# Gate and up projections as seven products of 2x2 blocks instead of eight

## Chip, cores and metric

The kernel runs on one core of a Trainium2 chip. The metric is device time in microseconds (us) of one execution of the whole program. Five engines work side by side, each with its own program in order: TensorE (PE in the profile: matmuls; PEld is its weight load), VectorE (DVE), ScalarE (ACT), GpSimd (POOL) and SyncE (SP), which issues the DMAs. They meet only at semaphores.

## The reference

Two layers of a sequence model over 528 positions (512 tokens and 16 leading ones) with 1024 channels. The change touches only the feed-forward part of the first layer, where the 512 token positions count:

```python
h2 = rmsnorm(h_res, norm2_w[l])
gu = h2 @ w_gate_up[l]
h_res = h_res + (jax.nn.silu(gu[..., :D_FF]) * gu[..., D_FF:]) @ w_down[l]
```

D_MODEL is 1024 and D_FF is 2816, so `w_gate_up` is 1024 x 5632: a gate half and an up half of 22 tiles of 128 columns each, every tile with 8 blocks of 128 x 128 along the 1024 input channels. The rest (gated delta rule, short convolutions, the second layer's convolution, pooling and recurrence) is the same in both kernels.

## The kernel before

**Number form.** Every large product is done in three passes to keep float32 quality. A float32 matrix w is held as w_hi (rounded to the float32 form that TensorE takes at full rate, `fp32r` in the rows) and w_lo = w - w_hi; the product is w_hi x r_hi + w_hi x r_lo + w_lo x r_hi.

**Weights.** They lie in HBM as a stream of units of 128 x 1024 float32 (512 KB): eight 128 x 128 blocks of one output tile. `RAW = 4` units are in flight. For unit u SyncE issues the DMA into `w_raw` once TensorE is through with unit u - 4 (`load_unit`, L1524 in the profile), ScalarE makes w_hi (`round_unit`, L417), GpSimd makes w_lo (`split_unit`, L423), and TensorE multiplies (`gemm`, L435). Activations lie transposed, channels on the partitions and tokens along the free dimension, so one matmul has a 128 x 128 block as its stationary side and 512 columns as its moving side.

**The stage around the change.** The output projection of the mixer ("out", 8 units) ends in the residual x. While it runs, VectorE adds the residual (L2540), ScalarE makes `h_hi` = round(x times norm weight) (L2157), VectorE `h_lo` (L2543); sums of squares (L2160, L2549) are gathered, and the factor of the norm is applied only behind the matmuls, because it is one number per token: it arrives as a 128 x 512 row through L1600, L1606 and L2166. Then follows "gu": for each j of `FT = 22`, one unit for the gate tile and one for the up tile, 8 blocks x 3 passes each, so 48 matmuls of 512 columns per j, into one PSUM bank for gate and one for up. The four banks allow two j in flight. Behind each j VectorE multiplies gate by the norm factor (L2559), ScalarE applies Silu (L2173), VectorE multiplies up by the factor (L2561) and gate by up (L2566), ScalarE rounds the result to `y_hi` (L2176) and GpSimd makes `y_lo` (L2869). "down" (24 units) then takes y_hi and y_lo.

**What sets the order.** Nothing is scheduled automatically: each engine's program is written out by hand, and an engine that waits holds up all behind it in its own program. In "gu" GpSimd has per j two `split_unit` and one y_lo, ScalarE two `round_unit`, Silu and y_hi, VectorE the three products named.

## Time and profile before

| what | value |
|---|---|
| device time, median of 3 runs (lowest to highest) | 1650.74 us (1649.98 to 1651.9) |
| span of the profiled execution | 1648.4 us |
| PE busy | 1622.5 us (98%), 9465 matmuls |
| DVE busy | 822.6 us (50%) |
| ACT busy | 699.7 us (42%) |
| POOL busy | 904.8 us (55%) |
| chain that ended last, PE's share | 88% |

The span of the profiled execution lies 2.3 us under the median of the timed runs. The busy time of PE is that of pipelined matmuls whose records overlap (a 512-column matmul has a record of 389 ns and the next one starts 227 ns behind it), so the step from one start to the next is what counts. Busy shares of the other engines are shares of the whole program; the stage that the change touches lies between 739 and 980 us.

### The profile page before, as it was taken

How to read it: one execution, taken by the hardware profiler on the slowest of the kernel's cores; microseconds unless marked ns; L12 is line 12 of the kernel's file. 1: busy time of each engine (PE TensorE's matmuls, PEld its weight loads, DVE VectorE, ACT ScalarE, POOL GpSimd, SP SyncE). 2: the span in 40 equal slices, each digit the busy share in tenths (PEclk: the TensorE clock that was granted, in tenths of full speed). 3: DMA queues.
4: the chain of work that ended last, by engine and by line, in shares of the span. 5: the costliest groups of instructions: out<-in, count | busy, mean ns of one | idle time of the engine just before them, and what ended most of it. 6: DMA issues, size and time to landing. Idle time of an engine off the chain costs nothing.

```text
span 1648.4 us, 23603 instructions
## 1 busy us (share of the span) xinstructions
PE 1622.5 (98%) x9465; PEld 1396.5 (85%) x9465; DVE 822.6 (50%) x1329; ACT 699.7 (42%) x1048; POOL 904.8 (55%) x515
## 2 busy tenths in 40 slices
PE   7999989999999999999999999999999999999998
PEld 7999988899998888888888888888888888888887
DVE  7778955735343001131212122128999972457744
ACT  6666554333233222243223333236543553366652
POOL 3455645333446445545555554458978665456661
PEclk9999989999999999999999999999999999999999
DMA  5586388564323243332233333333332422333332
GB/s 205 156 262 188 89 259 266 148 197 151 127 73 101 89 144 100 102 98 94 91 101 95 97 102 102 103 102 93 99 101 91 128 90 90 93 100 102 102 100 80
DMA packets 122357, 202.47 MB, mean 123 GB/s; under 512 B 32624, under 2 KB 73736, under 8 KB 122248
## 3 DMA queue, kind: packets, MB, share of 16 engines
q1 hardware_dynamic: 119912, 197.46, 38.4%
q10 hardware_dynamic: 2336, 3.51, 0.6%
q8 instruction: 75, 1.23, 0.3%
q14 instruction: 34, 0.28, 0.1%
HBM read 170.97 MB, written 29.97 MB: 122 GB/s over the span
## 4 chain that ended last, share of the span: by engine, by line
PE 88%; DVE 8%; ACT 1%; issue 1%; POOL 1%; DMA 0%; SPq 0%; DVEq 0%; ACTq 0%
PE ps L435 76%; PE ps L1928 3%; DVE cacc L2424 3%; DVE inv L667 1%; DVE prd L664 1%; PE ps L975 1%; PE ps L989 1%; PE ps L983 1%; PE ps L996 1%; PE ps L1000 1%; POOL hp L2790 1%; PE ps L942 1%; PE ps L961 1%; DMA x_in<-in_x 0%; PE ps L1898 0%
## 5 line engine op out<-in xcount | busy, mean ns | idle before, releaser
L423 POOL TENSOR_TENSOR w_lo<-w_raw,w_hi 128x1024 fp32r<-128x1024 f32 x264 | 633.5, 2408 | 422.9 <-ACT w_hi L417 410.5
L435 PE MATMUL ps<-hp,w_hi 128*128 128x512 f32 (+2 forms) x2432 | 595.0, 344 | 0.0
L435 PEld LDWEIGHTS ps<-hp,w_hi 128*128 128x128 f32 x2432 | 402.0, 189 | 53.3 <-issue 2.1
L435 PE MATMUL ps<-hp,w_lo 128*128 128x512 f32 (+2 forms) x1216 | 370.6, 342 | 0.0
L417 ACT ACTIVATE w_hi<-w_raw 128x1024 fp32r<-128x1024 f32 x264 | 277.2, 1053 | 136.7 <-DMA w_raw<-in_w 129.0
L435 PEld LDWEIGHTS ps<-hp,w_lo 128*128 128x128 f32 x1216 | 210.9, 189 | 26.2
L435 PE MATMUL ps<-n_hi,w_hi 128*128 128x512 f32 x464 | 180.7, 389 | 0.0
L435 PE MATMUL ps<-n_hi,w_lo 128*128 128x512 f32 x464 | 180.5, 389 | 0.0
L435 PE MATMUL ps<-n_lo,w_hi 128*128 128x512 f32 x464 | 180.5, 389 | 0.0
L1358 DVE SCALAR_TENSOR_TENSOR ps<-u_in,par,ps 128x511 f32<-128x511 f32 (+14 forms) x210 | 154.6, 739 | 6.5
L435 PEld LDWEIGHTS ps<-n_hi,w_lo 128*128 128x128 f32 x464 | 87.1, 188 | 18.2
L435 PEld LDWEIGHTS ps<-n_hi,w_hi 128*128 128x128 f32 x464 | 87.1, 188 | 18.1
L435 PEld LDWEIGHTS ps<-n_lo,w_hi 128*128 128x128 f32 x464 | 87.1, 188 | 18.0
L2424 DVE SCALAR_TENSOR_TENSOR cacc<-ps,par,cacc 128x528 f32<-128x528 f32 x96 | 73.5, 767 | 23.5 <-ACT cacc L1981 20.9
L2869 POOL TENSOR_TENSOR y_lo<-tmp,y_hi 128x512 fp32r<-128x512 f32 x22 | 28.5, 1294 | 100.9 <-ACT y_hi L2176 100.9
L2173 ACT ACTIVATE tmp<-tmp 128x512 f32<-128x512 f32 x22 | 13.9, 632 | 144.1 <-DVE tmp L2559 144.0
L435 PE MATMUL ps<-y_hi,w_hi 128*128 128x512 f32 x176 | 68.5, 389 | 0.0
L435 PE MATMUL ps<-y_lo,w_hi 128*128 128x512 f32 x176 | 68.5, 389 | 0.0
L435 PE MATMUL ps<-y_hi,w_lo 128*128 128x512 f32 x176 | 68.5, 389 | 0.0
L2561 DVE TENSOR_TENSOR ps<-ps,tmp 128x512 f32<-128x512 f32 x22 | 15.4, 699 | 99.8 <-PE ps L435 99.8
L2559 DVE TENSOR_TENSOR tmp<-tmp,ps 128x512 f32<-128x512 f32 x22 | 15.1, 688 | 89.2 <-PE ps L435 82.5
L435 PE MATMUL ps<-mx_hi,w_hi 128*128 128x512 f32 x144 | 56.3, 391 | 0.0
(434 smaller groups left out, 2609.0 us busy)
## 6 DMA issues: line engine op xcount, KB each, us to landing
w_raw<-in_w SPq DMA_DIRECT2D x264, 512.0 KB, 3.5
d_y<-zero SPq DMA_DIRECT2D x6, 688.0 KB, 6.0
d_x<-zero SPq DMA_DIRECT2D x6, 688.0 KB, 6.2
d_at<-at SPq DMA_DIRECT2D x16, 256.0 KB, 3.2
d_kc<-kc SPq DMA_DIRECT2D x16, 256.0 KB, 3.3
d_qd<-eg SPq DMA_DIRECT2D x16, 256.0 KB, 3.2
d_p<-dec SPq DMA_DIRECT2D x16, 256.0 KB, 3.4
AT<-d_at SPq DMA_DIRECT2D x16, 256.0 KB, 6.6
```

Of the source, the lines that this page charges most:

```text
L417: e.activation(w_hi[:, u % RAW, :], w_raw[:, u % RAW, :], ACT.Copy).then_inc(s_hi, 1)
L423: e.tensor_tensor(w_lo[:, u % RAW, :], w_raw[:, u % RAW, :], w_hi[:, u % RAW, :].bitcast(F32), ALU.subtract).then_inc(s_lo, 1)
L435: mm = e.matmul(ov, w, r[:, k, t0:t1], start=(first and n == 0 and p3 == 0), stop=(last and n == len(tiles) - 1 and p3 == 2))
L664: e.tensor_tensor(prd, blk[:, j + 1:, j:j + 1].to_broadcast([P, k, w]), inv[:, j:j + 1, 0:w].to_broadcast([P, k, w]), ALU.mult).then_inc(m ...
L667: e.tensor_tensor(inv[:, j + 1:, 0:w], inv[:, j + 1:, 0:w], prd, ALU.subtract).then_inc(m_sub.sem, 1)
L942: mm = e.matmul(bankv(LB[s], P, 64)[i, u], A[j, u, i], X[j, u, j], start=True, stop=True)
L961: mm = e.matmul(bankv(LB[s], P, 64)[j, u], T[i, u, 0:64], Y[i, u, i], start=True, stop=True)
L975: mm = e.matmul(bankv(QB, P, P)[:, u], SQ[s]["KC"][:, u], S[:, u], start=True, stop=True)
L1358: e.scalar_tensor_tensor(acc[:, t:SEQ], u_in[:, k, 0:SEQ - t], pcol("ca", k, TAPS - 1 - t), acc[:, t:SEQ], ALU.mult, ALU.add).then_inc(cl. ...
L1928: mm = e.matmul(ps[:, LBANK[j], :], w, r[:, k, :], start=(k == 0 and p3 == 0), stop=(k == LT - 1 and p3 == 2))
L2424: e.scalar_tensor_tensor(acc, ps[:, b:b + 2, t:t + HALF], pcol(QKV[what][0], h, t), acc, ALU.mult, ALU.add).then_inc(cv.sem, 1)
L2869: e.tensor_tensor(y_lo[:, j - 1, :], row(2 + (j - 1) % 2), y_hi[:, j - 1, :].bitcast(F32), ALU.subtract).then_inc(lo.sem, 1)
```

## The change

The 2 x 2 block form of a matrix product that needs seven products instead of eight (Strassen's, in Winograd's form) is applied once. The 2 x 2 blocks are: on the weight side gate tile j and up tile j against two neighbouring 128-channel blocks 2t and 2t+1; on the activation side these two channel blocks against the two halves of 256 tokens. One such step is called a quarter: n = 4j + t, t from 0 to 3, `GN = 88` quarters.

- **DMA:** a new stream `wg`, one quarter of 128 x 512 float32 (256 KB) at a time, five buffers `g_raw` (`load_quarter`): quarter n waits until TensorE is through with quarter n - 5.
- **GpSimd:** `sum_quarter` makes the sums of weight blocks, four 128 x 128 operations per quarter, each over two SBUF operands. y_lo of each j stays. The w_lo work (two 128 x 1024 operations per j) leaves it.
- **ScalarE:** `round_quarter` rounds all seven blocks (128 x 896), four buffers `g_hi`, four times per j.
- **VectorE:** `split_quarter` makes the remainders (128 x 896), four times per j; it takes two SBUF operands. `dve_joined` puts the seven products together: four more additions per j than before, which read PSUM; the norm factor is applied behind that, by two multiplications as before.
- **TensorE:** `pe_quarter`, 7 products x 3 passes = 21 matmuls of 256 columns per quarter, 84 per j in place of 48 of 512 columns. Some products land in one PSUM half and are added to several results later; the seven products of one j fill four banks, and j and j+1 use the two sets of four.
- **Activations:** during "out" VectorE makes for each t seven blocks of 256 columns from x times norm weight, ScalarE rounds them and VectorE makes their remainders.
- **down:** units 0 to 3 of "down" share memory with the quarters, so their loads wait for the last quarters, and their buffers are numbered anew (`lies`).

```diff
+GN = 4 * FT
+GRAW, GHI = 5, 4
+GW = 7 * P
+HALVES = 256
+GPROD = [(0, 0, 0, 0), (1, 1, 1, 0), (5, 4, 1, 1), (2, 6, 2, 0), (4, 3, 2, 1), (3, 5, 3, 0), (6, 2, 3, 1)]
...
+        def load_quarter(e, n):
+
+            if n >= GRAW:
+                e.wait_ge(*pg.at("quarter", n - GRAW + 1))
+            elif n:
+                e.wait_ge(s_pe, BASE["out"] + RAW + n)
+            e.dma_start(g_raw[n % GRAW][:, 0:4, :], a["wg"][n].rearrange("p (t m) -> p t m", m=P)).then_inc(s_quarter[n % GRAW][0], 16)
+
+        def sum_quarter(e, n):
+
+            r = g_raw[n % GRAW]
+            e.wait_ge(s_quarter[n % GRAW][0], s_quarter[n % GRAW][1] + 16 * (n // GRAW + 1))
+            e.tensor_tensor(r[:, 4, :], r[:, 3, :], r[:, 2, :], ALU.add).then_inc(pz.sem, 1)
+            e.wait_ge(*pz.at("quarter", 4 * n + 1))
+            e.tensor_tensor(r[:, 5, :], r[:, 4, :], r[:, 0, :], ALU.subtract).then_inc(pz.sem, 1)
+            e.tensor_tensor(r[:, 3, :], r[:, 0, :], r[:, 3, :], ALU.subtract).then_inc(pz.sem, 1)
+            e.wait_ge(*pz.at("quarter", 4 * n + 1 + 1))
+            e.tensor_tensor(r[:, 6, :], r[:, 1, :], r[:, 5, :], ALU.subtract).then_inc(pz.sem, 1)
+
+        def round_quarter(e, n):
+
+            if n < GN:
+                e.wait_ge(*pz.at("quarter", 4 * n + 3 + 1))
+                if n >= GHI:
+                    e.wait_ge(*pg.at("quarter", n - GHI + 1))
+                else:
+                    e.wait_ge(s_pe, BASE["out"] + RAW + 1 + n)
+                e.activation(g_hi[n % GHI][:], g_raw[n % GRAW][:], ACT.Copy).then_inc(ga.sem, 1)
+
+        def split_quarter(e, n):
+
+            if n < GN:
+                e.wait_ge(*ga.at("quarter", n + 1))
+                e.tensor_tensor(g_lo[n % GRAW][:], g_raw[n % GRAW][:], g_hi[n % GHI][:].bitcast(F32), ALU.subtract).then_inc(dg.sem, 1)
...
+            j, t = divmod(n, 4)
+            b0 = 4 * (j % 2)
+            e.wait_ge(*dg.at("quarter", n + 1))
+            if j == 0:
+                e.wait_ge(*hh.at("n2", 3 * t + 3))
+            for w, b, bank, half in GPROD:
+                first = t == 0 and half == 0
+                if first and j == 0:
+                    e.wait_ge(*dv.at("out", 5 + bank))
+                if first and j == 1 and bank == 0:
+                    e.wait_ge(*rt.at("n2", 2))
+                if first and j >= 2 and bank == 0:
+                    e.wait_ge(*dv.at("gu", j - 1))
+                wh, wl = g_hi[n % GHI][:, w, :], g_lo[n % GRAW][:, w, :]
+                bh, bl = hi_block(t, b), b_lo[t][:, b, :]
+                for p3, (l, r) in enumerate(((wh, bh), (wh, bl), (wl, bh))):
+                    mm = e.matmul(ps[:, b0 + bank, HALVES * half:HALVES * half + HALVES], l, r,
+                                  start=first and p3 == 0, stop=t == 3 and p3 == 2 and (half == 1 or bank == 0))
+            mm.then_inc(pg.sem, 1)
...
+        def dve_rows(e, j):
+
+            t, n = j // 2, pcol("norm2", j)
+            e.wait_ge(*dv.at("out", j + 1))
+            r = b_raw[t]
+            if j % 2 == 0:
+                e.tensor_scalar(r[:, 0:4:3, :], halves(x[:, j, :]), n, None, ALU.mult).then_inc(fd.sem, 1)
+            else:
+                e.tensor_scalar(r[:, 1:3, :], halves(x[:, j, :]), n, None, ALU.mult).then_inc(fd.sem, 1)
+                e.wait_ge(*fd.at("n2", 6 * t + 1 + 1))
+                e.tensor_tensor(r[:, 5, :], r[:, 2, :], r[:, 3, :], ALU.subtract).then_inc(fd.sem, 1)
+                e.tensor_tensor(r[:, 3, :], r[:, 3, :], r[:, 0, :], ALU.subtract).then_inc(fd.sem, 1)
+                e.wait_ge(*fd.at("n2", 6 * t + 3 + 1))
+                e.tensor_tensor(r[:, 4, :], r[:, 2, :], r[:, 3, :], ALU.subtract).then_inc(fd.sem, 1)
+                e.wait_ge(*fd.at("n2", 6 * t + 4 + 1))
+                e.tensor_tensor(r[:, 6, :], r[:, 1, :], r[:, 4, :], ALU.subtract).then_inc(fd.sem, 1)
+
+        def act_rows(e, j):
+
+            t = j // 2
+            for i in ((0,), (1, 2))[j % 2]:
+                e.wait_ge(*fd.at("n2", 6 * t + (0, 1, 5)[i] + 1))
+                e.activation(hi_piece(t, i), b_raw[t][:, PIECES[i], :], ACT.Copy).then_inc(hi.sem, 1)
+
+        def dve_rows_lo(e, t):
+
+            e.wait_ge(*fd.at("n2", 6 * t + 5 + 1))
+            for i in range(3):
+                e.wait_ge(*hi.at("n2", 3 * t + i + 1))
+                e.tensor_tensor(b_lo[t][:, PIECES[i], :], b_raw[t][:, PIECES[i], :], hi_piece(t, i).bitcast(F32), ALU.subtract).then_inc(hh.sem, 1)
+
+        def dve_joined(e, j, part):
+
+            b0, gate, mid = 4 * (j % 2), row(j % 2), row(2 + j % 2)
+            up = ps[:, b0 + 2, :]
+            n = 6 * j
+            if part == 0:
+                e.wait_ge(*ev.at("gu", 2 * j + 1))
+                e.tensor_tensor(halves(gate), both(mid[:, 0:HALVES]), halves(ps[:, b0 + 1, :]), ALU.add).then_inc(fd.sem, 1)
+                e.wait_ge(*fd.at("gu", n + 1))
+                far = ps[:, b0 + 2:b0 + 4, :].rearrange("p b n -> p (b n)")[:, HALVES:3 * HALVES]
+                e.tensor_tensor(halves(mid), both(gate[:, HALVES:]), halves(far), ALU.add).then_inc(fd.sem, 1)
+            if part == 1:
+                e.wait_ge(*fd.at("gu", n + 2))
+                e.tensor_tensor(halves(up), both(mid[:, HALVES:]), halves(up), ALU.add).then_inc(fd.sem, 1)
+                e.tensor_tensor(gate[:, HALVES:], mid[:, 0:HALVES], ps[:, b0 + 3, HALVES:], ALU.add).then_inc(fd.sem, 1)
+            if part == 2:
+                e.wait_ge(*fd.at("gu", n + 4))
+                if j == 0:
+                    e.wait_ge(*rt.at("n2", 2))
+                e.tensor_tensor(gate, gate, row(4), ALU.mult).then_inc(fd.sem, 1)
+                e.tensor_tensor(up, up, row(4), ALU.mult).then_inc(fd.sem, 1)
+            if part == 3:
+                e.wait_ge(*fd.at("gu", n + 6))
+                e.wait_ge(*ev.at("gu", 2 * j + 2))
+                e.tensor_tensor(mid, gate, up, ALU.mult).then_inc(dv.sem, 1)
...
-            for j in range(FT):
-                e.wait_ge(*(fd.at("gu", 2 * (j - 2) + 1) if j >= 2 else dv.at("out", 5 + 2 * j)))
-                gemm(e, BASE["gu"] + 2 * j, [ps[:, 2 * (j % 2), :]], TOK, h_hi, h_lo, K8,
-                     ready=(lambda k: hh.at("n2", k + 1)) if j == 0 else None).then_inc(s_pe, 1)
...
+            for n in range(GN):
+                pe_quarter(e, n)
+                if n == 1:
...
+            for j in range(FT):
+                e.wait_ge(*pg.at("quarter", 4 * j + 4))
+                if j >= 2:
+                    e.wait_ge(*lo.at("gu", j - 1))
+                e.activation(row(2 + j % 2, HALVES), ps[:, 4 * (j % 2), 0:HALVES], ACT.Copy).then_inc(ev.sem, 1)
+                round_quarter(e, 4 * j + 6)
+                round_quarter(e, 4 * j + 7)
+                if j == FT - 1:
+                    round_unit(e, BASE["down"])
+                    round_unit(e, BASE["down"] + 1)
+                e.wait_ge(*fd.at("gu", 6 * j + 5))
+                e.activation(row(j % 2), row(j % 2), ACT.Silu).then_inc(ev.sem, 1)
+                round_quarter(e, 4 * j + 8)
+                e.wait_ge(*dv.at("gu", j + 1))
+                e.activation(y_hi[:, j, :], row(2 + j % 2), ACT.Copy).then_inc(hi.sem, 1)
+                round_quarter(e, 4 * j + 9)
             e.wait_ge(*dg.at("lam", 3))
...
+            split_quarter(e, 4)
+            split_quarter(e, 5)
+
             for j in range(FT):
-                up = ps[:, 2 * (j % 2) + 1, :]
-                e.wait_ge(s_pe, BASE["gu"] + 2 * j + 1)
-                if j >= 2:
...
-                e.tensor_tensor(row(2 + j % 2), row(j % 2), ps[:, 2 * (j % 2) + 1, :], ALU.mult).then_inc(dv.sem, 1)
+                for part in range(4):
+                    dve_joined(e, j, part)
+                    split_quarter(e, 4 * j + 6 + part)
...
+            for j in range(FT):
+                for n in range(4 * j + 7, min(4 * j + 11, GN)):
+                    sum_quarter(e, n)
+                if j == FT - 1:
+                    split_unit(e, BASE["down"])
+                    split_unit(e, BASE["down"] + 1)
+                e.wait_ge(*hi.at("gu", j + 1))
+                e.tensor_tensor(y_lo[:, j, :], row(2 + j % 2), y_hi[:, j, :].bitcast(F32), ALU.subtract).then_inc(lo.sem, 1)
...
 
             if u >= RAW:
                 e.wait_ge(s_pe, u - RAW + 1)
-            e.dma_start(w_raw[:, u % RAW, :], a["w"][u]).then_inc(s_raw[u % RAW], 16)
+            if 0 <= u - BASE["down"] < RAW:
+                e.wait_ge(*pg.at("quarter", (GN - 3, GN - 3, GN, GN)[u - BASE["down"]]))
+            e.dma_start(w_raw[:, lies(u), :], a["w"][u]).then_inc(s_raw[u % RAW], 16)
 
```

The rows of the two programs in the order of each engine. First VectorE, two turns j of "gu" in the kernel before; tmp are the rows of 512 tokens in SBUF, ps is PSUM:

```order
437 L2559 TENSOR_TENSOR tmp<-tmp,ps 128x512
438 L2561 TENSOR_TENSOR ps<-ps,tmp 128x512
439 L2566 TENSOR_TENSOR tmp<-tmp,ps 128x512
440 L2559 TENSOR_TENSOR tmp<-tmp,ps 128x512
441 L2561 TENSOR_TENSOR ps<-ps,tmp 128x512
```

VectorE, one turn j of "gu" in the changed kernel; L532 is `split_quarter`, L600 to L617 `dve_joined`:

```order
560 L600 TENSOR_TENSOR tmp<-tmp,ps 128x512
561 L603 TENSOR_TENSOR tmp<-tmp,ps 128x512
562 L532 TENSOR_TENSOR g_lo_172<-g_raw_167,g_hi_176 128x896
563 L606 TENSOR_TENSOR ps<-tmp,ps 128x512
564 L607 TENSOR_TENSOR tmp<-tmp,ps 128x256
565 L532 TENSOR_TENSOR g_lo_173<-g_raw_168,g_hi_177 128x896
566 L612 TENSOR_TENSOR tmp<-tmp 128x512
567 L613 TENSOR_TENSOR ps<-ps,tmp 128x512
568 L532 TENSOR_TENSOR g_lo_169<-g_raw_164,g_hi_174 128x896
569 L617 TENSOR_TENSOR tmp<-tmp,ps 128x512
570 L532 TENSOR_TENSOR g_lo_170<-g_raw_165,g_hi_175 128x896
```

Three instructions per j have become eleven; five of them (the four L532 and L612) read two SBUF operands, where none did before.

GpSimd in "gu" of the kernel before, one turn and the beginning of the next:

```order
159 L2869 TENSOR_TENSOR y_lo<-tmp,y_hi 128x512
160 L423 TENSOR_TENSOR w_lo<-w_raw,w_hi 128x1024 x2
161 L2869 TENSOR_TENSOR y_lo<-tmp,y_hi 128x512
162 L423 TENSOR_TENSOR w_lo<-w_raw,w_hi 128x1024 x2
163 L2869 TENSOR_TENSOR y_lo<-tmp,y_hi 128x512
```

GpSimd in the changed kernel, one and a half of the four quarters of a turn (with what they wait for: s_x and s_zf are the DMA, s_pz its own previous operation, s_rnd ScalarE's y_hi):

```order
207 L3042 TENSOR_TENSOR y_lo<-tmp,y_hi 128x512 [waits s_rnd]
208 L511 TENSOR_TENSOR g_raw_165<-g_raw_165 128x128 [waits s_x1]
209 L513 TENSOR_TENSOR g_raw_165<-g_raw_165 128x128 [waits s_pz]
210 L514 TENSOR_TENSOR g_raw_165<-g_raw_165 128x128
211 L516 TENSOR_TENSOR g_raw_165<-g_raw_165 128x128 [waits s_pz]
212 L511 TENSOR_TENSOR g_raw_166<-g_raw_166 128x128 [waits s_x2]
213 L513 TENSOR_TENSOR g_raw_166<-g_raw_166 128x128 [waits s_pz]
```

Two long operations per j have become sixteen short ones, and y_lo of j stands behind the sums of quarters 4j+7 to 4j+10.

ScalarE in the changed kernel, one turn; L526 is `round_quarter`, L2337 copies the shared product out of PSUM, L2344 is Silu:

```order
473 L2337 ACTIVATE tmp<-ps 128x256 [waits s_pg]
474 L526 ACTIVATE g_hi_176<-g_raw_164 128x896 [waits s_pg,s_pz]
475 L526 ACTIVATE g_hi_177<-g_raw_165 128x896 [waits s_pg,s_pz]
476 L2344 ACTIVATE tmp<-tmp 128x512 [waits s_fold]
477 L526 ACTIVATE g_hi_174<-g_raw_166 128x896 [waits s_pg,s_pz]
478 L2347 ACTIVATE y_hi<-tmp 128x512 [waits s_dv]
479 L526 ACTIVATE g_hi_175<-g_raw_167 128x896 [waits s_pg,s_pz]
```

The third rounding of a turn stands behind Silu and the fourth behind y_hi, which both wait for VectorE; VectorE's next remainder waits for each rounding.

## Rows read from the trace of the kernel before

**Rows 1.** The page: busy times, and the chain that ended last.

```profile
PE 1622.5 (98%) x9465; PEld 1396.5 (85%) x9465; DVE 822.6 (50%) x1329; ACT 699.7 (42%) x1048; POOL 904.8 (55%) x515
...
PE 88%; DVE 8%; ACT 1%; issue 1%; POOL 1%; DMA 0%; SPq 0%; DVEq 0%; ACTq 0%
```

**Rows 2.** Chain from 600 to 960 us: start us, us, what.

```profile
745.51 5.61 PE ps L435 x24
...
752.01 208.12 PE ps L435 x918
```

**Rows 3.** Timeline, 736 to 981 us: start us, us, engine, line, operation, [idle before <-releaser].

```profile
739.32 0.69 DVE L2540 TENSOR_TENSOR x<-x_res,ps 128x512 f32<-128x512 f32 x1 [3.49 <-PE ps L435]
...
942.48 0.69 DVE L2559 TENSOR_TENSOR tmp<-tmp,ps 128x512 f32<-128x512 f32 x1 [4.02 <-PE ps L435]
...
953.36 0.69 DVE L2559 TENSOR_TENSOR tmp<-tmp,ps 128x512 f32<-128x512 f32 x1 [4.02 <-PE ps L435]
...
980.36 0.39 PE L435 MATMUL ps<-y_hi,w_hi 128*128 128x512 f32 x1
```

**Rows 4.** Timeline of PE, 1628 to 1633 us, from 512 to 256 columns.

```profile
1628.44 0.39 PE L1928 MATMUL ps<-yo_lo,w_hi 128*128 128x512 f32 x1
1628.67 0.39 PE L1928 MATMUL ps<-yo_hi,w_lo 128*128 128x512 f32 x1
1628.89 0.28 PE L1898 MATMUL ps<-yo_hi,w_hi 128*128 128x256 f32 x1
...
1633.09 0.28 PE L1898 MATMUL ps<-yo_hi,w_lo 128*128 128x256 f32 x1
```

**Rows 5.** Groups by shape: xcount | busy us, mean ns | idle before us <-releasers.

```profile
L423 POOL TENSOR_TENSOR w_lo<-w_raw,w_hi 128x1024 fp32r<-128x1024 f32 x264 | 633.5, 2408 | 422.9 <-ACT w_hi L417 410.5 <-DVE cacc L2424 12.4
L2869 POOL TENSOR_TENSOR y_lo<-tmp,y_hi 128x512 fp32r<-128x512 f32 x22 | 28.5, 1294 | 100.9 <-ACT y_hi L2176 100.9
L2901 POOL TENSOR_TENSOR tmp<-tmp,small 128x16 f32<-128x16 f32 x4 | 0.9, 222 | 0.3
L2390 DVE TENSOR_TENSOR wba_lo<-wba,wba_hi 128x1024 fp32r<-128x1024 f32 x1 | 1.2, 1215 | 0.0
L2549 DVE TENSOR_TENSOR tmp<-tmp 128x512 f32<-128x512 f32 x7 | 4.8, 685 | 0.0
L2761 DVE TENSOR_TENSOR x<-x,ps 128x256 f32<-128x256 f32 x2 | 0.8, 418 | 2.3 <-PE ps L1898 2.3
L417 ACT ACTIVATE w_hi<-w_raw 128x1024 fp32r<-128x1024 f32 x264 | 277.2, 1053 | 136.7 <-DMA w_raw<-in_w 129.0 <-DVE m L2525 5.4 <-POOL me_lo L2858 1.4
L2176 ACT ACTIVATE y_hi<-tmp 128x512 fp32r<-128x512 f32 x22 | 13.6, 617 | 4.1 <-DVE tmp L2566 4.1
```

**Rows 6.** Timeline of DVE and POOL, 638 to 643 us.

```profile
638.41 4.74 POOL L423 TENSOR_TENSOR w_lo<-w_raw,w_hi 128x1024 fp32r<-128x1024 f32 x2
...
642.18 1.52 DVE L2534 TENSOR_TENSOR tmp<-tmp,m 128x512 f32<-128x512 f32 x1
```

**Rows 7.** Timeline of DVE and POOL, 1618 to 1624 us.

```profile
1618.47 5.38 POOL L423 TENSOR_TENSOR w_lo<-w_raw,w_hi 128x1024 fp32r<-128x1024 f32 x2 [3.64 <-ACT w_hi L417]
...
1619.29 2.31 DVE L2756 TENSOR_TENSOR tmp<-tmp 128x512 f32<-128x512 f32 x1
```

**Rows 8.** One line each: duration ns min/median/max, with PSUM or SBUF beside the row.

```profile
L2559 DVE TENSOR_TENSOR tmp<-tmp,ps x22: 686/687/689, 752.7 to 975.1; 128x512 f32<-128x512 f32 x22
```

**Rows 9.** DMA issues: KB each, median us to landing.

```profile
w_raw<-in_w SPq DMA_DIRECT2D x264, 512.0 KB, 3.5
d_kc<-kc SPq DMA_DIRECT2D x16, 256.0 KB, 3.3
```

**Rows 10.** Windows: busy us of PE, PEld, DVE, ACT, POOL, granted clock, DMA.

```profile
208.00:210.00 2.00, 0.66 (x4) 0.59 (x4) 0.78 (x4) 1.99 (x4) 0.00 (x0) 0.89 0.87 138
210.00:212.00 2.00, 2.00 (x11) 2.00 (x11) 0.00 (x0) 2.00 (x8) 0.00 (x0) 0.50 0.66 172
```

157 lines of the change are left out of this document (90 added, 67 removed).

## The prediction

> **What bounds the kernel now.** I read the page's busy times and chain first: PE is busy for 98% and carries 88% of the chain [rows 1]. The chain between 600 and 960 us shows whether that holds in the stage that changes: it is PE alone, 208 us without a step to another engine [rows 2]. So "gu" is bound by TensorE's issue of matmuls, and the timeline gives its pace: VectorE's first product of one j starts at 942.48 us and that of the next at 953.36 [rows 3], 10.88 us for 48 matmuls, 226.7 ns each. The stage lasts from 739.3 to 980.4 us [rows 3], 241.1 us: 22 x 10.88 = 239.4 and 1.7 for the matmuls of the norm. In one j GpSimd works 2 x 2.41 + 1.29 = 6.1 us and ScalarE 2 x 1.05 + 2 x 0.62 = 3.4 us [rows 5]; both are hidden.
>
> **TensorE's part.** At the kernel's end a 256-column matmul with its own weights runs: 36 of them start from 1628.89 to 1633.09 us [rows 4], 4.20 us over 35 steps, 120 ns. 512 columns took 226.7 ns, so half the columns cost 53% of the time: some 13 ns per matmul don't shrink. A j becomes 84 x 120 = 10.08 us instead of 10.88. All 22 would save 17.6 us, 1.1% of the program, if everything else stayed hidden. That is the most the change can bring; the eighth of the columns saved (29.9 us) is eaten up in part by twice the number of instructions.
>
> **What has to fit into 10.08 us.** GpSimd: sixteen operations of 128x128 and y_lo. The trace has no 128x128 there. From below 128x16 takes 222 ns and from above 128x512 takes 1294 ns [rows 5]; the line between them gives 222 + 112 x 2.16 = 464 ns. 16 x 0.46 + 1.29 = 8.7 us: by itself this fits, with 1.4 us to spare. VectorE: four remainders of 896 columns. 512 take 685 ns and 1024 take 1215 [rows 5], so 896 take 1.08 us. Three multiplications and three additions of 512 and one of 256 columns (0.42 us) [rows 5] come to 4.5 us: 8.8 us together. ScalarE: 4 x 0.93 (scaled between 617 ns at 512 and 1053 at 1024) plus 0.62 + 0.62 + 0.4 is 5.4 us. Each alone fits.
>
> **They do not fit beside each other.** This is the step on which the forecast rests. VectorE's operations on SBUF and PSUM keep their time while GpSimd works (L2559: 686, 687, 689 ns) [rows 8]. Those with two SBUF operands don't. L2534 takes 1.52 us where GpSimd's operation that runs beside it ends at 638.41 + 4.74 = 643.15; 643.15 + 0.6 is where L2534 ends (643.70) [rows 6]. It waited for GpSimd's operation to be over, then did its 0.6 us. And GpSimd pays as well: two w_lo take 5.38 us when such an operation falls between them against 4.74 alone [rows 6, 7], 0.64 us, the VectorE operation's whole time. So the two take turns, one instruction at a time. In the changed kernel GpSimd's sums always read two SBUF operands, and so do VectorE's four remainders and L612. One turn of "gu" then needs, one after the other: GpSimd's 8.7 us, four remainders at 0.64 + 0.40 (384 more columns at 1.035 ns, from the slope above) = 1.04, together 4.2, and L612 0.64. Sum 13.5 us. I take 13.4, as GpSimd's start may overlap a little. That is more than PE's 10.08 and more than the 10.88 of before, so GpSimd becomes the bound; PE waits for remainders some 3 us in every turn.
>
> The Trainium skill speaks of this in two places. "SBUF — State Buffer", section "Who interferes with whom", calls the port pair of VectorE and GpSimd an exclusive lock held for the whole instruction, also for VectorE instructions with two SBUF inputs; rows 6 and 7 agree. "Advanced Engine Details and Errata", section "Mode Summary", names only VectorE's two-port modes as what interferes; the remainders are no such instructions, and by that sentence the turn would be that of the second rival below. The 1.52 us speaks against it.
>
> The bounds of the 13.4: GpSimd's short operation could take less, since part of the 222 ns is its start, which may pass while VectorE holds the port: five times 0.19 us, and 0.05 less on each of the sixteen, gives 11.7. Or more: 0.55 each, and a gap of 0.08 behind the ten operations that wait for their predecessor or a DMA, gives 15.6. 13.4 stays, the line between the two nearest rows.
>
> **The edges.** Head: the first quarters are prepared during "out", whose units take 5.4 us each with VectorE and GpSimd mostly idle. Behind the last unit VectorE has the residual (0.69), a multiplication, four differences of 256 columns (4 x 0.42), the sum of squares, and remainders of 256, 512 and 1024 columns (0.42 + 0.69 + 1.2) and then quarter 3's remainder: 6.5 + 1.1 = 7.6 us; TensorE wants quarter 3 at 3 x 2.52 = 7.6 us. No loss, at most 3 us. The turns begin to be paced by GpSimd at quarter 7: its load waits until quarter 2 is done, 8.4 us into the stage, the DMA takes 3.3 us (256 KB) [rows 9], so the sums start at 11.7. From there 81 quarters at 13.4 / 4 = 3.35 us are 271.4 us; behind the last come a rounding, a remainder and the quarter's matmuls, 0.95 + 1.1 + 2.5 = 4.6. The stage takes 11.7 + 271.4 + 4.6 = 287.7 us, which is 46.6 more than 241.1. Tail: units 0 and 1 of "down" are rounded only when all quarters are done (in ScalarE's program they stand behind the wait for quarter 88), so TensorE waits 0.4 + 1.05 + 2.41 = 3.9 us for the first w_lo; before, "down" began without a gap [rows 3]. Unit 1 comes 2.4 us later, inside the 5.4 us of unit 0; unit 2 is loaded after the last quarter, 3.5 us [rows 9], and ready at 7.4 where it is wanted at 14.8. DMA volume is the same. All other stages are untouched.
>
> **Sum.** 1648.4 + 46.6 + 3.9 = 1698.9 us of span; the timed median lies 2.3 us above the span: 1701 us, 50.5 more than before (3.1%).
>
> **Rivals.** (a) TensorE stays the bound: waits for the port fall into idle time. The stage takes 241.1 - 17.6 = 223.5, with tail 3.9 and head 1: 12.7 us less, 1638 us. For it: each engine alone has time to spare. Against it: 13.4 > 10.08 by rows 6 and 7. (b) The remainders don't wait, and what decides is the hand-over between VectorE and ScalarE. Per turn VectorE needs six steps of 0.62, one of 0.35 and four of 1.04, 8.2 us, and stands still twice: behind L612 until Silu (0.54) and the third rounding (0.93) are through, 0.9 us beyond L613; and behind L617 until y_hi (0.54) and the fourth rounding (0.93) are through, 1.6 us. 10.7 us a turn: 11.7 + 20.25 x 10.7 + 4.6 + 3.9 = 236.9, 4 us less than before, 1647 us. The point between gain and loss is a turn of 10.9 us. (c) Both add up: the remainders wait for GpSimd inside the hand-over chain, GpSimd stands still at y_lo until y_hi is there, and a turn reaches 15.6 us: 332.2 + 3.9, 95 us more, 1746 us. (d) TensorE's clock falls, because it now pauses 3 us in every turn. The rows show it once: behind 0.66 us of work in 2 us the granted clock is 0.50 in the next 2 us [rows 10], the level of 1.2 GHz. The pauses here are three or four short ones per turn, between bursts of 2.5 us, so PE works three quarters of the time, more than there. With 256 columns at the low level, about 227 ns (as many ns as 512 at the high one), a turn would be 84 x 0.227 = 19.1 us: 22 of them are 420 us, 179 + 4 more, 1834 us. The Trainium skill, "TensorE: Matmul & The Clock Gate", section "HAM oscillation — how this bites in real kernels", describes a kernel whose waits between groups throw the clock back each time; this is that case's mechanism.
>
> **How the numbers follow.** Forecast 0.70 (turn of 12.3 to 14.4 us, 1679 to 1721), (a) 0.08, (b) 0.08, (c) 0.10, (d) 0.04. Two in ten may be left out: (a), a part of (b) and (d). The lower end takes in the turn of 11.7 (287.7 - 34.4 is 253.3, and with the tail 16 more than before, 1667 us), the upper end most of (c): 1667 to 1740. About 0.2% is what a measurement of this kernel can tell. Faster by more: (a) and half of (b), 0.11; within: 0.04, the other half of (b); slower 0.85.
>
> **What would show it.** In the changed kernel's profile: matmuls of 256 columns 120 ns apart within a quarter; the first product of a j (L600) starting every 13.4 us; L532 at a mean well over 1.1 us (1.3 to 1.5, a wait for a short GpSimd operation in front), while L606, which reads PSUM, stays at 0.69; L511 to L516 with a shortest duration near 0.46 us and a longest of 1.5; GpSimd busy for over 90% of the stage; PE waiting for L532; a gap of some 4 us ahead of the first y_hi matmul. The forecast is wrong if L532 shows 1.08 us beside a busy GpSimd, or if 128x128 on GpSimd takes far less than 0.46 us.

## The result, and the profile after

The changed kernel takes 1689.64 us (median of 4, 1687.26 to 1691.24) against 1651.32 us of the kernel before in the same session (1649.98 to 1652.34). The ratio is 1.0231, with a 95% interval of 1.0216 to 1.0245: slower by 2.3%. Predicted were 1701 us. The profiled execution spans 1686.7 us against 1648.4, 38.3 us more, where the prediction's sum had 50.5.

The page of the changed kernel: busy times, the chain that ended last, and two groups of section 5 (line, engine, operation, tiles, count | busy us, mean ns | idle before). They answer to [rows 1].

```profile
PE 1622.0 (96%) x10257; PEld 1427.0 (85%) x10257; DVE 1012.9 (60%) x1533; ACT 744.3 (44%) x1118; POOL 1037.7 (62%) x823
PE 72%; DVE 16%; POOL 4%; issue 4%; ACT 3%; DMA 1%; DVEq 0%; SPq 0%; ACTq 0%
...
L532 DVE TENSOR_TENSOR g_lo<-g_raw,g_hi 128x896 fp32r<-128x896 f32 x88 | 121.8, 1385 | 54.2 <-ACT g_hi L526 54.2
L511 POOL TENSOR_TENSOR g_raw<-g_raw 128x128 f32<-128x128 f32 x88 | 101.6, 1154 | 8.3 <-DMA g_raw<-in_wg 8.3
```

PE's part in the chain fell from 88% to 72%. What took its place is VectorE and GpSimd. The next fence shows windows of the changed kernel: one turn (from one j's remainder behind y_lo to the next j's), and the length of the stage (PE, PEld, DVE, ACT, POOL busy us, granted clock, DMA share, GB/s).

```profile
855.58:867.84 12.26, 10.64 (x87) 10.19 (x86) 9.75 (x12) 5.01 (x8) 11.95 (x18) 1.00 0.31 87
760.00:1010.00 250.00, 218.95 (x1736) 210.16 (x1735) 199.44 (x227) 102.89 (x144) 239.03 (x342) 1.00 0.31 89
```

A turn takes 12.26 us, and GpSimd is busy for 11.95 of them (239.0 of 250 over the stage), at a granted clock of 1.00. VectorE is busy for 9.75 of them; the rest it waits. How GpSimd spends its time shows the timeline of VectorE and GpSimd over the first third of that turn (start us, us):

```profile
855.58 1.75 DVE L532 TENSOR_TENSOR g_lo<-g_raw,g_hi 128x896 fp32r<-128x896 f32 x1 [1.54 <-ACT g_hi L526]
856.34 1.30 POOL L511 TENSOR_TENSOR g_raw<-g_raw 128x128 f32<-128x128 f32 x1
857.25 0.68 DVE L600 TENSOR_TENSOR tmp<-tmp,ps 128x512 f32<-128x512 f32 x1
857.72 0.46 POOL L513 TENSOR_TENSOR g_raw<-g_raw 128x128 f32<-128x128 f32 x1
857.96 0.69 DVE L603 TENSOR_TENSOR tmp<-tmp,ps 128x512 f32<-128x512 f32 x1
858.14 0.46 POOL L514 TENSOR_TENSOR g_raw<-g_raw 128x128 f32<-128x128 f32 x1
858.56 0.46 POOL L516 TENSOR_TENSOR g_raw<-g_raw 128x128 f32<-128x128 f32 x1
858.56 1.40 DVE L532 TENSOR_TENSOR g_lo<-g_raw,g_hi 128x896 fp32r<-128x896 f32 x1
858.98 1.31 POOL L511 TENSOR_TENSOR g_raw<-g_raw 128x128 f32<-128x128 f32 x1
859.89 0.68 DVE L606 TENSOR_TENSOR ps<-tmp,ps 128x512 f32<-128x512 f32 x1
860.36 0.46 POOL L513 TENSOR_TENSOR g_raw<-g_raw 128x128 f32<-128x128 f32 x1
```

Three things are to be seen. Beside L600, L603 and L606, which read PSUM, a sum on GpSimd keeps its 0.46 us, and the next begins 0.42 us later. Where a remainder (L532, two SBUF operands) runs, one sum becomes 1.30 us long. And the remainder pays for it: 1.75 us where it meets y_lo, 1.40 where it meets a sum. Over all of the kernel, by line (shortest/median/longest, ns):

```profile
L532 DVE TENSOR_TENSOR g_lo<-g_raw,g_hi x88: 1079/1372/1773, 738.4 to 1008.0; 128x896 fp32r<-128x896 f32 x88
L606 DVE TENSOR_TENSOR ps<-tmp,ps x22: 680/683/695, 761.6 to 1014.4; 128x512 f32<-128x512 f32 x22
L511 POOL TENSOR_TENSOR g_raw<-g_raw x88: 457/1301/1387, 727.4 to 1003.5; 128x128 f32<-128x128 f32 x88
```

The ends of the stage. At its start TensorE stops for 4.37 us after 15 matmuls of quarter 0. It waits for the residual add of the last output tile (L2714), which stands on VectorE behind three b_lo remainders (L591) and two weight remainders. At its end "down" starts 3.89 us late. PE and DVE in the timeline, and windows of two us (columns as above):

```profile
741.47 2.41 DVE L591 TENSOR_TENSOR b_lo<-b_raw,b_hi 128x256 fp32r<-128x256 f32 x3
743.81 2.60 DVE L532 TENSOR_TENSOR g_lo<-g_raw,g_hi 128x896 fp32r<-128x896 f32 x2
746.33 0.68 DVE L2714 TENSOR_TENSOR x<-x_res,ps 128x512 f32<-128x512 f32 x1
747.06 0.40 PE L552 MATMUL ps<-b_hi,g_hi 128*128 128x256 f32 x1 [4.37 <-DVE x L2714]
...
748.00:750.00 2.00, 2.00 (x11) 2.00 (x11) 1.93 (x5) 0.92 (x2) 0.00 (x0) 0.50 0.16 29
...
739.46:753.18 13.72, 9.36 (x61) 8.92 (x60) 13.39 (x21) 7.28 (x11) 7.79 (x10) 0.88 0.15 41
...
1013.90 5.15 POOL L459 TENSOR_TENSOR w_lo<-w_raw,w_hi 128x1024 fp32r<-128x1024 f32 x2 [0.76 <-ACT w_hi L453]
1016.35 0.47 PE L471 MATMUL ps<-y_hi,w_hi 128*128 128x512 f32 x1 [3.89 <-issue]
...
1018.00:1020.00 2.00, 2.00 (x6) 1.54 (x6) 0.25 (x1) 1.69 (x2) 2.00 (x2) 0.50 0.00 0
```

Behind both pauses the granted clock falls to 0.50. In the three windows of two us from 746 on it is 0.83, 0.50 and 0.82, and in those from 1016 on 0.74, 0.50 and 0.91, which makes some three us at half the clock at either end.

Where the 38.3 us lie: from the first product of the stage to the first y_hi matmul 740.75 to 1016.35 are 275.6 us. In the kernel before these two stand at 739.12 and 980.36 [rows 3], which is 241.2 (the 241.1 of the prediction counts from 739.3), so the stage is 34.4 us longer; it begins 1.6 us later on the time axis, and the rest of the program is 2.3 us longer. The 1.6 lies within the scatter: in the runs below, with the same matmuls ahead of the stage, that first product falls between 738.60 and 741.83. Within the stage L600 comes first at 759.29 and for the 21st time at 1004.43, 245.1 us for 20 turns.

### The profile page after: what moved, and what is told of

Its sections match the earlier page's. It is cut to its first block, busy times and chain, and to the rows that moved or that the text cites. A ratio compares the mean times of both kernels' runs of the same rounds, so it can differ in the third digit from the quotient of the medians.

```text
span 1686.7 us, 25851 instructions
## 1 busy us (share of the span) xinstructions
PE 1622.0 (96%) x10257; PEld 1427.0 (85%) x10257; DVE 1012.9 (60%) x1533; ACT 744.3 (44%) x1118; POOL 1037.7 (62%) x823
## 4 chain that ended last, share of the span: by engine, by line
PE 72%; DVE 16%; POOL 4%; issue 4%; ACT 3%; DMA 1%; DVEq 0%; SPq 0%; ACTq 0%
PE ps L471 59%; DVE g_lo L532 4%; PE ps L2086 3%; DVE cacc L2594 3%; ACT g_hi L526 2%; POOL g_raw L511 1%; DVE inv L823 1%; PE ps L552 1%; DVE prd L820 1%; PE ps L1131 1%; PE ps L1145 1%; POOL g_raw L516 1%; PE ps L1139 1%; DVE tmp L612 1%; PE ps L1152 1%
## 5 line engine op out<-in xcount | busy, mean ns | idle before, releaser
L459 POOL TENSOR_TENSOR w_lo<-w_raw,w_hi 128x1024 fp32r<-128x1024 f32 x220 | 531.4, 2422 | 408.8 <-ACT w_hi L453 396.3
L471 PE MATMUL ps<-hp,w_hi 128*128 128x268 f32 (+2 forms) x1728 | 378.3, 326 | 0.0
L471 PEld LDWEIGHTS ps<-hp,w_hi 128*128 128x128 f32 x1728 | 270.1, 190 | 26.4 <-issue 2.3
L471 PE MATMUL ps<-hp,w_lo 128*128 128x268 f32 (+2 forms) x864 | 233.8, 323 | 0.0
L552 PE MATMUL ps<-b_lo,g_hi 128*128 128x256 f32 x616 | 174.6, 283 | 0.0
L552 PE MATMUL ps<-b_hi,g_hi 128*128 128x256 f32 x462 | 136.8, 296 | 35.4 <-DVE tmp L617 22.3
L471 PEld LDWEIGHTS ps<-hp,w_lo 128*128 128x128 f32 x864 | 145.1, 189 | 12.2
L532 DVE TENSOR_TENSOR g_lo<-g_raw,g_hi 128x896 fp32r<-128x896 f32 x88 | 121.8, 1385 | 54.2 <-ACT g_hi L526 54.2
L552 PE MATMUL ps<-b_hi,g_lo 128*128 128x256 f32 x462 | 131.0, 284 | 0.0
L552 PEld LDWEIGHTS ps<-b_lo,g_hi 128*128 128x128 f32 x616 | 117.9, 191 | 0.0
L511 POOL TENSOR_TENSOR g_raw<-g_raw 128x128 f32<-128x128 f32 x88 | 101.6, 1154 | 8.3 <-DMA g_raw<-in_wg 8.3
L526 ACT ACTIVATE g_hi<-g_raw 128x896 fp32r<-128x896 f32 x88 | 82.9, 943 | 49.6 <-POOL g_raw L516 49.6
```

Source lines behind the costliest of these rows:

```text
L459: e.tensor_tensor(w_lo[:, lies(u), :], w_raw[:, lies(u), :], w_hi[:, u % RAW, :].bitcast(F32), ALU.subtract).then_inc(s_lo, 1)
L471: mm = e.matmul(ov, w, r[:, k, t0:t1], start=(first and n == 0 and p3 == 0), stop=(last and n == len(tiles) - 1 and p3 == 2))
L511: e.tensor_tensor(r[:, 4, :], r[:, 3, :], r[:, 2, :], ALU.add).then_inc(pz.sem, 1)
L526: e.activation(g_hi[n % GHI][:], g_raw[n % GRAW][:], ACT.Copy).then_inc(ga.sem, 1)
L532: e.tensor_tensor(g_lo[n % GRAW][:], g_raw[n % GRAW][:], g_hi[n % GHI][:].bitcast(F32), ALU.subtract).then_inc(dg.sem, 1)
L552: mm = e.matmul(ps[:, b0 + bank, HALVES * half:HALVES * half + HALVES], l, r, start=first and p3 == 0, stop=t == 3 and p3 == 2 and (half = ...
```

## The experiments

Two theories stood after the result. In both, VectorE's operations with two SBUF operands and GpSimd's take turns, as the prediction had it; they differ in what sets the turn of 12.26 us. A: GpSimd, held up by the two-SBUF operations of VectorE, is the bound. B: the hand-over loop is: VectorE works, waits 0.93 us and 1.54 us in a turn for a rounding on ScalarE, and goes on; its remainders are a part of the loop. The chain of the changed kernel spoke for B, since it runs through L532, L600, L603, L606, L612 and L526, not through the sums.

**e1_no_sums: the sums without their work.** The four sums of a quarter act on one column; blocks 4 to 6 come by a second load of the same weights, so the results of gate and up are then not those of the layer.

```diff
+            e.dma_start(g_raw[n % GRAW][:, 4:7, :], a["wg"][n][:, 0:3 * P].rearrange("p (t m) -> p t m", m=P)).then_inc(s_quarter[n % GRAW][0], 16)
...
-            e.tensor_tensor(r[:, 4, :], r[:, 3, :], r[:, 2, :], ALU.add).then_inc(pz.sem, 1)
+            e.tensor_tensor(r[:, 4, 0:1], r[:, 3, 0:1], r[:, 2, 0:1], ALU.add).then_inc(pz.sem, 1)
...
```

> GpSimd's four operations per quarter shrink from 128 columns to one; the blocks 4 to 6 come by a second DMA of the same weights instead (so the gate and up products are of other weights; same sizes everywhere else). In the changed kernel a turn of one j is 12.27 us. Theory A (VectorE and GpSimd take turns, GpSimd is the bound: 16 x 0.42 + 1.26 of its own, 0.3 of gaps, 3.8 of waiting for VectorE): GpSimd falls to some 16 x 0.2 + 1.3 = 4.5 us and the turn to the VectorE-ScalarE hand-over, 10.7 to 11.0 us; remainders 1.08 to 1.2 us. Theory B (the hand-over loop of VectorE and ScalarE is the bound, 10.7 us plus its 1.55 us of waits for the port): also 10.7 to 11.3. Rival C (no turns: remainders are slow for another reason, DMA or TensorE reading beside): remainders stay near 1.38 us and the turn near 12.2. Span by A and B: 21 x 1.2 = 25 to 33 us under the 1686.7 of the changed kernel, by C within 3.

1661.03 us (one run). The window of one turn, the remainder (here L533) by line, and TensorE's wait at the head of the stage:

```profile
886.72:897.80 11.08, 10.55 (x86) 10.17 (x85) 8.57 (x12) 5.01 (x8) 6.88 (x18) 1.00 0.55 165
L533 DVE TENSOR_TENSOR g_lo<-g_raw,g_hi x88: 1076/1091/1458, 736.6 to 979.9; 128x896 fp32r<-128x896 f32 x88
...
744.37 0.39 PE L553 MATMUL ps<-b_hi,g_hi 128*128 128x256 f32 x1 [1.80 <-DVE x L2715]
```

The turn falls by 1.2 us to 11.08, and the remainder's median from 1372 to 1091 ns: three out of four are no longer held; the fourth still meets y_lo (1.45 us). That a remainder waits because of GpSimd's sums is thereby shown, and the rival that it is slow for another reason falls; A is not told from B, since both expected a turn near this one. 11.08 is not 10.1 either: with GpSimd out of the way another limit stands there, B's loop. In this turn VectorE's 8.57 us of work and its two waits for a rounding (0.93 and 1.54) make 11.04 of the 11.08. (The profile's chain takes two quarters of matmuls on TensorE for the middle part of that turn; they end 0.1 us from where VectorE's part does, so a third limit stands there as well.)

**e2_set_remainders and e7_set_and_ahead: remainders that hold nobody.** The remainder becomes a memset of the same tile, without an input, so w_lo is left out of the gate and up products; it is also shorter (0.81 us for 1.08). e7 also has the roundings of e3 below.

```diff
-                e.tensor_tensor(g_lo[n % GRAW][:], g_raw[n % GRAW][:], g_hi[n % GHI][:].bitcast(F32), ALU.subtract).then_inc(dg.sem, 1)
+                e.memset(g_lo[n % GRAW][:].bitcast(F32), 0.0).then_inc(dg.sem, 1)
```

> VectorE's remainder is replaced by setting the same 128 x 896 to zero, which reads no operand (so w_lo is left out of the gate and up products); waits and order are the same. GpSimd's sums stay at full size. A and B: GpSimd's first operation of a quarter falls from a median of 1.30 us to 0.46, GpSimd is busy some 8.0 + 0.3 + 0.4 = 8.8 us per turn, and the loop VectorE-ScalarE is 10.7 - 4 x 0.25 = 9.7 to 10.0 us plus 0.3 for the one multiplication on two SBUF operands: TensorE becomes the bound at 84 x 0.120 = 10.1 us a turn. Rival C: sums stay at 1.3 us. The stage of gate and up is then some 228 us (241.1 in the kernel before) and the span 1640 us.

> The changed kernel with the remainders replaced by a memset of the same tile (0.81 us, no input; g_lo then holds zeros) and the two roundings one place earlier on ScalarE. With the memset alone the turn was 10.27 us. If that was the DVE-ACT hand-over loop, the turn falls to about 10.1 (84 matmuls of 120 ns). If it was TensorE's own pace with its small gaps, it stays at 10.2 to 10.3. The time then is 1645 to 1649 us: what the change could bring at most with remainders that hold nobody up.

1648.89 us and 1646.70 us (one run each; the kernel before lay between 1648.62 and 1652.91, so e2 cannot be told from it, and e7 lies 2 us under its lowest run). The memset of e2 by line and the window of one of its turns; then, for e7, the same window and its first product of a j in the timeline:

```profile
L532 DVE MEMSET g_lo<- x88: 805/805/805, 739.1 to 967.3; 128x896 f32 x88
...
891.30:901.57 10.27, 10.27 (x86) 10.10 (x85) 7.05 (x12) 5.01 (x9) 9.26 (x18) 1.00 0.37 108
```

```profile
891.30:901.57 10.27, 10.27 (x89) 10.27 (x88) 7.42 (x12) 5.12 (x7) 8.94 (x17) 1.00 0.35 103
889.51 0.69 DVE L600 TENSOR_TENSOR tmp<-tmp,ps 128x512 f32<-128x512 f32 x1 [1.15 <-ACT tmp L2337]
899.55 0.69 DVE L600 TENSOR_TENSOR tmp<-tmp,ps 128x512 f32<-128x512 f32 x1 [1.14 <-ACT tmp L2337]
```

In e2 the turn is 10.27 us, in e7 10.04 (889.51 to 899.55), which is 84 matmuls at 119.5 ns: at last TensorE's own pace. In e2 the loop still added 0.2. Yet the e7 span is only 3.8 us below that of before, though 22 turns of 0.84 us would be 18; e2's span, expected at 1640 us, was 1647.1. The rest went at the ends. The stage of e7 lasts from 741.60 to 973.21, 231.6 us, where 22 x 10.04 are 220.9: even with light remainders the edges inside it cost 10.7 us (1.8 in the kernel before), among them a wait of 3.25 us at the start and one of 3.89 at the end. The program behind the stage is 3.4 us longer than before, and begins with a granted clock of 0.50 (974 to 978 us); the last 2.5 us are the later begin of the stage.

**e3_rounds_ahead: the loop alone.** ScalarE rounds quarter 4j+8 ahead of Silu and 4j+9 ahead of y_hi, so that VectorE doesn't find the rounding missing.

```diff
+                round_quarter(e, 4 * j + 8)
                 e.wait_ge(*fd.at("gu", 6 * j + 5))
                 e.activation(row(j % 2), row(j % 2), ACT.Silu).then_inc(ev.sem, 1)
-                round_quarter(e, 4 * j + 8)
+                round_quarter(e, 4 * j + 9)
                 e.wait_ge(*dv.at("gu", j + 1))
                 e.activation(y_hi[:, j, :], row(2 + j % 2), ACT.Copy).then_inc(hi.sem, 1)
-                round_quarter(e, 4 * j + 9)
```

> Only ScalarE's order changes: the third rounding of a turn ahead of Silu, the fourth ahead of y_hi, so that VectorE's third and fourth remainder wait neither for Silu nor for y_hi. All work is the same, and the output too. Theory A (GpSimd, held up by VectorE at the port, is the bound): the stalls of 0.93 and 1.54 us in front of the remainders shrink but the turn stays at 12.0 to 12.3 us, span 1681 to 1687. Theory B (the loop VectorE-ScalarE is the bound): the loop loses 0.9 + 1.5 us less what the port takes back, turn 10.8 to 11.3 us, span 1660 to 1668. This run tells A from B.

1686.83 us (1685.92 to 1690.06), ratio 1.022 [1.0203, 1.0237]: unchanged. The chain of this kernel over one turn (start us, us, what), and its window:

```profile
890.42 0.43 POOL g_raw L514
890.85 1.27 POOL g_raw L516
892.12 1.26 POOL y_lo L3042
893.38 1.28 POOL g_raw L511
894.65 0.07 issue
894.72 0.46 POOL g_raw L513
895.18 0.42 POOL g_raw L514
895.61 0.42 POOL g_raw L516
896.03 0.42 POOL g_raw L511
...
890.48:902.77 12.29, 10.50 (x86) 10.12 (x85) 9.29 (x11) 5.11 (x8) 11.98 (x18) 1.00 0.32 86
```

The loop is out of the chain and the turn is the same 12.29 us: it is GpSimd alone now, sum behind sum. That shows A for the kernel as it was changed, though the chain of that kernel ran through VectorE and ScalarE: where two limits lie this close, the chain names only one of them. The rows also give the terms, from one start to the next: a free sum 0.42, a held one 1.27, so a hold costs 0.84 us; y_lo 1.26.

**e8_sums_dve: GpSimd relieved alone.** The sums of one quarter in four are made by VectorE, in the 1.54 us in which it stands still.

```diff
+MINE = [n for n in range(10, 88) if n % 4 == 2]
...
                     dve_joined(e, j, part)
+                    if part == 3 and 4 * j + 10 in MINE:
+                        sum_quarter(e, 4 * j + 10)
...
-                    sum_quarter(e, n)
+                    if n not in MINE:
+                        sum_quarter(e, n)
```

> One of the four quarters' sums per turn (quarters 10, 14, ... 86) moves from GpSimd to VectorE, into VectorE's stall of 1.54 us in front of the fourth remainder; four operations of 128x128 at 0.2 us each are some 0.9 us. Theory A: GpSimd's turn loses 4 x 0.42 + 0.08 = 1.8 us and gets back 0.5 to 0.8 of new waiting: 11.0 to 11.3 us; the loop of VectorE and ScalarE, 10.7 and 1.3 of waits, is then the bound, 11.3 to 12.0; span 1667 to 1681. Theory B: the loop is the bound already and only its waits for the port change: 12.0 to 12.4, span 1682 to 1690.

1683.29 us (1681.87 to 1684.83), ratio 1.0195 [1.018, 1.021]. The window of a turn, and the first two of the waits between 760 and 1000 us (engine, line waited for: us in total, times, longest):

```profile
888.25:900.28 12.03, 10.66 (x87) 10.22 (x86) 10.41 (x16) 5.02 (x8) 9.51 (x14) 1.00 0.31 89
ACT tmp L2351 <- DVE tmp L619: 58.9, 20, 3.1
POOL y_lo L3052 <- ACT y_hi L2354: 45.8, 20, 2.3
```

GpSimd now has 2.5 us of air in a turn and waits for y_hi, so the turn of 12.03 is the loop of VectorE and ScalarE: B's limit, 0.23 us under A's. The time is the one that was expected by B; A had 1667 to 1681, with a loop that begins to limit between 11.3 and 12.0. Both answers hold together: GpSimd's limit is the upper one, and the loop's lies right under it. Each edit alone meets the other limit. The loop comes to 12.03, and not to the 11.08 of e1, because its remainders are held by the sums that are left on GpSimd (in that turn 1.50, 1.40 and 1.38 us against 1.45, 1.08 and 1.08, and L612's counterpart 0.95 against 0.68).

**e9_all: both limits moved**, and the two "down" units rounded earlier (the edits of e3, e8 and e4).

> The changed kernel with three edits in the stage: one quarter in four has its four weight sums on VectorE instead of GpSimd, ScalarE rounds two quarters one place earlier in its order, and the two down units are rounded earlier in the last turn. By theory A (GpSimd, held up by VectorE, is the bound, and the DVE-ACT hand-over loop lies 0.25 us under it) only both edits together can bring the turn below both: GpSimd then has 12.2 - 1.8 + 0.9 for the conflicts with the moved sums, so 11.2 to 11.4 us per turn, 20 to 22 us less than the changed kernel over the stage, and still longer than the 10.88 of before. By theory B (the loop alone) it is 10.7 to 11 us. If VectorE's own work (9.75 + 0.9 busy, plus what is left of its stalls) is the next bound, it stays near 11.8.

1673.65 us (1672.01 to 1674.40), ratio 1.0138 [1.0123, 1.0153]: 16 us faster than the changed kernel.

```profile
864.71:876.22 11.51, 10.52 (x87) 10.13 (x86) 10.06 (x16) 5.01 (x7) 9.69 (x14) 1.00 0.30 87
```

The turn is 11.51, a little over A's 11.2 to 11.4: y_lo still waits for y_hi once in a turn (1.58 us in this one). Together the two edits give 0.75 us a turn, alone 0.23 and nothing. 11.51 is still more than 10.88.

**e4_tail: the end of the stage.** The roundings of "down" units 0 and 1 stand ahead of the last copy out of PSUM.

```diff
+                if j == FT - 1:
+                    round_unit(e, BASE["down"])
+                    round_unit(e, BASE["down"] + 1)
                 e.wait_ge(*pg.at("quarter", 4 * j + 4))
...
-                if j == FT - 1:
-                    round_unit(e, BASE["down"])
-                    round_unit(e, BASE["down"] + 1)
```

> The changed kernel with one edit on ScalarE: in the last turn the weights of the first two down units are rounded ahead of the last copy out of PSUM instead of behind it. In the changed kernel TensorE starts the first y_hi matmul 3.89 us after its last gate/up product (issue), and the granted clock is 0.74 and 0.50 in the 4 us behind it. If the pause comes from the chain last products, remainder sums on VectorE, Silu, y_hi that all stand behind those roundings on ScalarE, the pause falls by the two roundings (some 2 us) and the clock stays up: about 2 to 4 us faster than the changed kernel. If the pause is the hand-over chain alone and the roundings lay in its waits, nothing moves.

1689.31 us (1686.21 to 1690.79): no gain. PE, DVE and POOL of this kernel, and its window around the end of the stage (columns as above):

```profile
1015.01 4.68 POOL L459 TENSOR_TENSOR w_lo<-w_raw,w_hi 128x1024 fp32r<-128x1024 f32 x2
1015.88 0.69 DVE L600 TENSOR_TENSOR tmp<-tmp,ps 128x512 f32<-128x512 f32 x1 [2.86 <-ACT tmp L2340]
1017.46 0.77 PE L471 MATMUL ps<-y_hi,w_hi 128*128 128x512 f32 x1 [3.10 <-issue]
...
1012.00:1026.00 14.00, 10.90 (x45) 9.01 (x45) 8.15 (x18) 7.21 (x11) 7.59 (x5) 0.76 0.23 75
```

The pause falls by 0.8 us only, from 3.89 to 3.10: the first w_lo now stands behind y_lo on GpSimd, until 1015.0. The last joins start about a us later against the last product, behind the two roundings, and the clock stays low for longer: 0.66, 0.50, 0.50 and 0.64 in the windows of two us from 1016 on. Of the two cases expected, a gain of 2 to 4 us or none, the second came, though the pause did shrink; where the 0.8 us went is not shown.

**e11_head and e14_head2: the start of the stage.** In e11 the residual add of the last tile goes ahead of two weight remainders and of three b_lo remainders. In e14 that tile's rows and norm sum go ahead of them too, with only quarter 1's remainder between. The edit of e11:

```diff
+                e.wait_ge(s_pe, BASE["out"] + j + 1)
+                e.tensor_tensor(x[:, j, :], x_res[:, j, :], ps[:, j % 4, :], ALU.add).then_inc(dv.sem, 1)
                 if j == KT - 1:
                     split_quarter(e, 1)
                     split_quarter(e, 2)
-                e.wait_ge(s_pe, BASE["out"] + j + 1)
-                e.tensor_tensor(x[:, j, :], x_res[:, j, :], ps[:, j % 4, :], ALU.add).then_inc(dv.sem, 1)
+                    dve_rows_lo(e, 2)
...
-                if j % 2 == 0 and j:
+                if j % 2 == 0 and 0 < j < 6:
```

> The changed kernel with one edit on VectorE at the start of the stage: the residual add of the last output tile goes ahead of the remainders of quarters 1 and 2 and ahead of three b_lo remainders, all of which stood in front of it. The product of that add frees the PSUM bank that quarter 0 needs. In the changed kernel TensorE waits 4.37 us there, and the clock falls to 0.50 for two us after. If the order on VectorE is what makes the wait, the wait goes to under 0.5 us and the dip with it: 4 to 6 us faster than the changed kernel. If the stage is bound by GpSimd from its first quarter (its sums for quarters 3 to 6), the gain is given back later in the stage: under 1.5 us faster.

> The changed kernel with another order on VectorE at the head of the stage: the residual add of the last output tile, then the remainder of quarter 1, then that tile's own rows and its part of the norm's sum, and only then the b_lo and weight remainders that stood ahead. (With the add alone moved forward the 4.37 us wait went away and one of 4.94 us came, for the norm's sum over the last tile, which quarter 2 stands behind on TensorE.) If the order is the cause, the waits of TensorE in the first 15 us of the stage fall from 4.4 to under 1.5 us and the run is 3 to 5 us faster than the changed kernel. If the amount of VectorE's work there is the cause (three more remainders of 1.1 to 1.3 us each than TensorE's time leaves room for), TensorE waits some 2 to 4 us in any order, and the run is within 2 us of the changed kernel.

1690.80 us (1689.76 to 1692.68) and 1689.28 us (1687.62 to 1690.15), both as the changed kernel. TensorE's waits in the first 16 us, of e11 and then of e14:

```profile
751.98 1.87 PE L1762 MATMUL ps<-cf,tmp 128*128 128x1 f32 x8 [4.94 <-DVE tmp L2721]
```

```profile
746.06 1.05 PE L1762 MATMUL ps<-cf,tmp 128*128 128x1 f32 x8 [0.68 <-DVE tmp L2719]
750.18 0.58 PE L552 MATMUL ps<-b_hi,g_hi 128*128 128x256 f32 x1 [3.07 <-DVE g_lo L532]
754.39 1.16 PE L1768 MATMUL ps<-cf,small 128*128 128x128 f32 x8 [0.16 <-DVE small L2727]
```

The 4.37 us for the residual are gone in both. In their place come 4.94 us for the norm's sum, or 0.68, 3.07 and 0.16, 3.9 together. In three orders TensorE waits 3.9 to 4.9 us, and in the changed kernel VectorE is busy for 13.39 of the first 13.72 us: that speaks for the amount of its work and against the order. The runs with the old order and less to do on VectorE agree. With memsets for remainders (e7) the wait is 3.25 us, and without the sums (e1) it is 1.80 us, as that fence shows: there the same three b_lo and two weight remainders take 2.16 and 2.09 us, not 2.41 and 2.60, and VectorE comes to them 1.8 us earlier against TensorE's first product. So a good part of the head's wait, too, is what the sums on GpSimd do to VectorE. How much each part contributes is not separated.

**e12_all_head and e15_all_head2**: the stage edits of e9 with the head of e11, and those of e3 and e8 with the head of e14.

> All edits of the stage (one quarter in four summed on VectorE, two roundings earlier, two down units earlier in the last turn) and the residual add of the last output tile moved forward. If the three losses (turn, head, tail) are separate, the savings add up: 20 to 22 us from the turn, 4 to 6 from the head, 2 to 4 from the tail, so about 1656 to 1663 us, still slower than before (1651). If the head's gain is given back to GpSimd, it equals the kernel with the stage edits alone.

> The changed kernel with that order at the head, one quarter in four summed on VectorE, and two roundings earlier on ScalarE (the last turn is left as it was). The kernel with the stage edits alone ran in 1673.65 us with a turn of 11.50 us. If the head's wait was order, 1669 to 1671; if it was amount, 1672 to 1674. In both cases slower than before, since a turn of 11.5 us is longer than 10.88.

1675.28 us (1672.51 to 1676.27), ratio 1.0146 [1.0131, 1.0161], and 1671.99 us (1670.21 to 1673.88), ratio 1.0126 [1.0109, 1.0143]. The head's edits add nothing that can be told from e9's 1673.65. No version with seven products ran in less time than the kernel before, except the two that leave the remainders out, and of these only e7 lies outside the range of its runs.

## Why the prediction was right, and where it was not

**TensorE's part** held. The matmuls of 256 columns start 120 ns apart, and where nothing else limits (e7) a turn takes 10.04 us against the predicted 10.08.

**Each engine alone** held nearly: a 128x128 sum costs 0.46 us as interpolated from [rows 5], but in a row only 0.42, so GpSimd's own work is 16 x 0.42 + 1.26, 8.0 us instead of 8.7.

**The turn** is where the sum was mis-sized: 13.4 predicted, 12.26 measured (bounds 11.7 to 15.6). The mechanism read from [rows 6] and [rows 7], that GpSimd and VectorE's operations on two SBUF operands take turns, is what e1 and e2 show, and that GpSimd is the bound is what e3 shows. The terms were too large: the sums themselves by 0.7 us, and the holds. A remainder was counted with its whole 1.04 us and L612 with 0.64, 4.8 together; on GpSimd they cost 0.84 and 0.45, 3.8 together (4 x 0.84 + 0.45). So it is as if some 0.2 us of GpSimd's short operation passed while VectorE holds the port; that is worked out from the two durations, and no run shows what happens inside. It was the reasoning of the lower bound (0.19 us each), which was nearer than the value taken. With gaps of 0.3 us that is 12.1 against the measured 12.26. What had not been seen is that the loop of rival (b), with held remainders in it, comes to 12.03 (as far as e8 shows it, with a quarter of the sums moved), so that either limit alone would have given nearly this time. Nor does TensorE wait for remainders alone, as the prediction had it: in the turn from 855.58 on its longest wait is 1.16 us, for L617, with which VectorE gives the PSUM banks of a j back. The rule of the Trainium skill's "SBUF — State Buffer", section "Who interferes with whom", that "a DVE instruction with two SBUF inputs contends with a GpSimd instruction that reads SBUF", agrees in kind (L532 has two SBUF inputs and takes up to 1.77 us beside GpSimd, 1.08 alone). The block for the whole instruction it states of VectorE's two-port modes; the prediction applied it to two SBUF inputs, and there a remainder of 1.08 us lengthened a sum by only 0.84. The note under "Advanced Engine Details and Errata", section "Mode Summary", by which GpSimd and VectorE's two-port instructions block each other, would, taken alone, have left L532 at 1.08 throughout, and the traces speak against that reading.

**The head** failed as a step: "no loss, at most 3 us". The count of VectorE's work behind the last output tile was 7.6 us against 7.6 wanted. It left out what stands ahead of that tile's residual add: two weight remainders of 1.3 us and three b_lo remainders of 0.8 each, 5.0 us by the rows above. The add frees the PSUM bank that quarter 0 needs, so TensorE waited 4.37 us. The sum also took VectorE and GpSimd as mostly idle ahead of it and gave the port no share there; in e1, with the same order and without the sums, TensorE waited 1.80 us.

**The tail** of 3.9 us came out at 3.89. What the sum did not have is what follows a pause of four us, at either end: matmuls at half the clock for some three us, which costs half of that each time (an estimate from the granted clocks above). Together with the head it took back a part of what the shorter turn gave: 20 turns of 1.14 us less than predicted are 22.8, and the span is only 12.2 under the sum. That the total came out within a percent of the measured time is therefore in part luck: the turn was taken too long, the edges too short.

**The rivals.** (a), TensorE stays the bound, is refuted by the turn itself (12.26 us and not 10.08) and by e1, in which it moves with the sums. Had it held, its 1638 us would still have been too low: e7, which comes nearest to that case, took 1646.7, for the edges. (b) had the loop right but not its condition, that the remainders don't wait: the loop stands at 11.08 without the sums (predicted 10.7; the remainder beside y_lo takes 0.37 us more than the others) and at 12.03 with them. (c), both add up, did not come: the two limits lie beside each other (12.26 and 12.03) and overlap. (d), the clock, did not come in the turns: 1.00 from 760 to 1010 us, with waits of 0.5 to 1.2 us between bursts; it fell only behind the two long pauses.

## What to carry to other kernels

Before moving work onto an idle engine, add up what it does alone, and add for each operation of the other engine that shares its port what that one holds; here an eighth of the products saved could give at most 0.8 us a turn, and the turn became 2.2 longer than TensorE's own 10.04. When a step removes a bound by a few per cent, list every limit within those per cent first (here three: 12.26, 12.03, 11.5): each one lifted alone shows nothing or little, as e3 (0 us a turn) and e8 (0.23) did. At the edges of a stage count all that stands in the engine's queue ahead of the operation that frees a buffer, not only what belongs to the last tile.

## What the runs showed of the hardware

A hold does not cost the two engines the same: a remainder of 1.08 us beside GpSimd's sums lengthens one sum by 0.84 us and is itself lengthened by 0.3 us (1.37 to 1.40), or by 0.7 where it meets y_lo (1.75). A memset of the same tile on VectorE (0.81 us, no input) left the sums at a median of 463 ns:

```profile
L511 POOL TENSOR_TENSOR g_raw<-g_raw x88: 451/463/1727, 727.9 to 963.4; 128x128 f32<-128x128 f32 x88
```

A 128x128 sum of two SBUF operands took 0.46 us on GpSimd and 0.28 to 0.29 us on VectorE (e8). And a single pause of TensorE of three to five us at either end of the stage was followed in the runs here by a granted clock near 0.50 for three us or more. The one pause of 1.80 us (e1) was not: the clock stayed at 1.00, as it did in turns with waits of 0.5 and 1.2 us (the turn from 855.58 on).
